# Query evictions inside the tiles, a later search, and state-space tables begun during the gated layer

## What was changed

In the expert layer ScalarE evicts the first half of the next head's query inside tile 1 and the second half inside tile 2; it copies the current query behind the first pair instead of ahead of it; TensorE computes the scores one pair later; VectorE adds up the unit before earlier and begins the search one pair later. In the gated layer `ple_a` the second input and the sigmoids move to other memory, the state-space parameters are loaded there, and VectorE makes one step of the tables of angles behind each of tiles 1 to 6. The exponential and the sines of `ssm_in` move ahead of its first tile.

```diff
 # loads
                     if name == "ple_a":
                         sp.wait_ge(row_used, UNITS * TOPK - 4)
-                        sp.dma_start(pT, A["p_ple_a"]).then_inc(p_loaded, 16)
+                        sp.dma_start(pT_a, A["p_ple_a"]).then_inc(p_loaded, 16)
+                        stream(name, ahead=True)
+                        sp.dma_start(spar, A["ssm_par"]).then_inc(ssm_loaded, 16)
+                        ...
+                        sp.dma_start(sbc, A["ssm_bc"]).then_inc(ssm_loaded, 16)
...
                 if name == "ssm_in":
-                    stream(name, ahead=True)
-                    sp.wait_ge(stage_done, after(before))
-                    ...
+                    stream(name)
 # TensorE, between the pairs of a unit
-                            if i == 0 and not (last and T >= 2):
+                            if i == 1 and not (last and T >= 2):
                                 scores(n + 2, T % 2, h + (T + 2) // NT)
 # ScalarE, experts
-                def queries(h):
-                    for half in range(2):
-                        ac.wait_ge(q_mm, h * 2 + (half + 1))
-                        ac.activation(qT[:, half, :], banks[6 + half][:, :], ACT.Copy).then_inc(q_ev, 1)
+                def query_half(h, half):
                     ac.drain()
+                    ac.wait_ge(q_mm, h * 2 + (half + 1))
+                    ac.activation(qT[:, half, :], banks[6 + half][:, :], ACT.Copy).then_inc(q_ev, 1)
 
                 def head(h, last=False):
                     for T in range(NT):
                         n = h * NT + T
-                        if not (last and T >= 2):
-                            query(n + 2, T % 2, (T + 2) % NT)
                         for i in range(TOPK // PAIR):
                             weights(n, T % 2, i)
                             diags(n, T % 2, i)
+                            if i == 0 and T == 2 and not last:
+                                query_half(h + 1, 1)
+                                ac.drain()
+                            if i == 0 and not (last and T >= 2):
+                                query(n + 2, T % 2, (T + 2) % NT)
+                            if i == 2 and T == 1 and not last:
+                                query_half(h + 1, 0)
                         if not (last and T >= 2):
                             exps(n + 2, T % 2)
-                        if T == 1 and not last:
-                            ac.drain()
-                            queries(h + 1)
 # ScalarE, ssm_in (the first exponential, of dt, moves into ple_a)
-                ac.wait_ge(ssm_loaded, 64)
-                ac.activation(small[:, 0, :], spar[:, 2, :], ACT.Exp).then_inc(prep, 1)
-
                 for n in range(KT):
-                    if n == NBANK:
+                    if n == 0:
                         ac.wait_ge(prep, 2)
                         ac.activation(bigM, bigM, ACT.Exp)
                         ac.activation(AI, bigP, ACT.Sin)
 # VectorE, experts: unit()
                     dots(n, par, T, 1)
+                    if not first:
+                        add_up(n - 1, 1 - par, (T - 1) % NT, fresh)
+                    weigh(n, par, 1)
+                    dots(n, par, T, 2)
+                    weigh(n, par, 2)
                     if top_next:
                         key_best(n + 2)
-                    weigh(n, par, 1)
-                    dots(n, par, T, 2)
-                    if not first:
-                        add_up(n - 1, 1 - par, (T - 1) % NT, fresh)
-                    weigh(n, par, 2)
                     dots(n, par, T, 3)
 # VectorE, ple_a: one step behind the tile n (reduce_step is one operation of the old reduce_angle)
+            def angle_step(n):
+                if n == 1:
+                    ve.wait_ge(ssm_loaded, 64)
+                    ve.wait_ge(prep, 1)
+                    ve.tensor_tensor(ld, lr, dt, ALU.mult)
+                    ve.tensor_tensor(th, li, dt, ALU.mult)
+                    ...
+                    for i in range(5):
+                        reduce_step(th, tmp, i)
+                elif n == 2:
+                    powers = kpow.unsqueeze(1).broadcast_to(G16)
+                    ve.tensor_tensor(bigP, each(th, 2 * CH), powers, ALU.mult)
+                    ve.tensor_tensor(bigM, each(ld, 2 * CH), powers, ALU.mult)
+                    ve.drain()
+                elif n == 3:
+                    reduce_step(bigP, bigN, 0)
+                elif n == 4:
+                    reduce_step(bigP, bigN, 1)
+                    reduce_step(bigP, bigN, 2)
+                elif n == 5:
+                    reduce_step(bigP, bigN, 3)
+                elif n == 6:
+                    reduce_step(bigP, bigN, 4)
+                    ve.tensor_copy(th8, bigP[:, :, 2 * CH - 1])
+                    ve.drain().then_inc(prep, 1)
...
+                    if name == "ple_a":
+                        angle_step(n)
 # VectorE, ssm_in: the same operations go, angles(0) stays
-                reduce_angle(th, tmp)
-                ...
-                reduce_angle(bigP, bigN)
-                ve.tensor_copy(th8, bigP[:, :, 2 * CH - 1])
-                ve.drain().then_inc(prep, 1)
                 if stage("ssm"):
+                    ve.drain()
                     angles(0)
                 ve.wait_ge(prep, 3)
```

More of the change, by code:

```diff
@@ L268, in build @@
         ps = parts_of(R, 3072, 2, SEQ)
+        pT_a, ps_a, sg_a = view(Z, 6144, 2, SEQ), parts_of(Z, 7168, 2, SEQ), view(Z, 0, 2, SEQ)
         p_loaded, sg_ready, p_split = sem("p_loaded"), sem("sg_ready"), sem("p_split")
@@ L437, in _ @@
                         sp.wait_ge(row_used, UNITS * TOPK - 4)
-                        sp.dma_start(pT, A["p_ple_a"]).then_inc(p_loaded, 16)
+                        sp.dma_start(pT_a, A["p_ple_a"]).then_inc(p_loaded, 16)
+                        stream(name, ahead=True)
+                        sp.dma_start(spar, A["ssm_par"]).then_inc(ssm_loaded, 16)
+                        sp.dma_start(kpow, A["ssm_k"]).then_inc(ssm_loaded, 16)
+                        sp.dma_start(jnum, A["ssm_j"]).then_inc(ssm_loaded, 16)
+                        sp.dma_start(sbc, A["ssm_bc"]).then_inc(ssm_loaded, 16)
                     if name == "ple0":
@@ L443, in _ @@
                         sp.dma_start(lamv, A["lam"]).then_inc(kv_loaded, 16)
+                    stream(name, rest=(name == "ple_a"))
+                if name == "ssm_in":
                     stream(name)
-                if name == "ssm_in":
-                    stream(name, ahead=True)
-                    sp.wait_ge(stage_done, after(before))
[L448 to L452, removed]
                     for n in range(KT):
@@ L599, in paired @@
                             pe.wait_ge(p_split, PLES.index(name) + 1)
-                        product(banks[(2 * u + 1) % NBANK], u % NSPLIT, KT, 2, ps, first_of_slab=False)\
-                            .then_inc(mm_done, 1)
+                        product(banks[(2 * u + 1) % NBANK], u % NSPLIT, KT, 2, ps_a if name == "ple_a" else ps,
+                                first_of_slab=False).then_inc(mm_done, 1)
             def halves(name, x, ready, base):
@@ L1125, in p_high @@
                 for i in range(2):
-                    ac.activation(ps[:, i, 0, :], pT[:, i, :], ACT.Copy).then_inc(p_hi, 1)
+                    to, of = (ps_a, pT_a) if name == "ple_a" else (ps, pT)
+                    ac.activation(to[:, i, 0, :], of[:, i, :], ACT.Copy).then_inc(p_hi, 1)
             def norm_root(i):
@@ L1345, in sigmoids @@
                         ac.wait_ge(evac_done, used(t0 + 2 * n - 3))
-                    ac.activation(sg[:, n % 2, :], banks[t % NBANK][:, :], ACT.Sigmoid)\
+                    ac.activation((sg_a if name == "ple_a" else sg)[:, n % 2, :], banks[t % NBANK][:, :], ACT.Sigmoid)\
                       .then_inc(sg_ready, 1)
@@ L1359, in ple @@
                     high_parts(name, xs)
+                    ac.wait_ge(ssm_loaded, 64)
+                    ac.activation(small[:, 0, :], spar[:, 2, :], ACT.Exp).then_inc(prep, 1)
                 sigmoids(name, 0, then)
@@ L1684, in p_low @@
                     ve.wait_ge(p_hi, 2 * PLES.index(name) + i + 1)
-                    ve.tensor_tensor(low(ps[:, i, 1, :]), pT[:, i, :], ps[:, i, 0, :], ALU.subtract)
+                    to, of = (ps_a, pT_a) if name == "ple_a" else (ps, pT)
+                    ve.tensor_tensor(low(to[:, i, 1, :]), of[:, i, :], to[:, i, 0, :], ALU.subtract)
                 ve.drain().then_inc(p_split, 1)
@@ L2026, in _, with each, reduce_step @@
                 barrier(ve, "peer")
+            dt, ld, th, fr, fi, den, nr, ab, th8, decay8, tmp = [small[:, i, :] for i in range(11)]
+            lr, li = spar[:, 0, :], spar[:, 1, :]
+            G16 = [P, GROUPS, 2 * CH]
+            def each(x, n):
+                return x.unsqueeze(2).broadcast_to([P, GROUPS, n])
+            def reduce_step(x, n, i):
+                if i == 0:
```

(22 more changed lines are left out.)

## What the kernel has to compute

```python
def peer(x, w_q, sub_keys, expert_u, expert_v):      # 8 heads, 16 experts a head out of 16384
    q = nf @ w_q                                      # per head two halves of 128
    v1, i1 = top_k(q1 . k1, 16); v2, i2 = top_k(q2 . k2, 16)
    vals, ci = top_k((v1[:, None] + v2[None, :]).reshape(t, 8, 256), 16)
    idx = i1[ci // 16] * 128 + i2[ci % 16]
    gates = softmax(vals)
    act = gelu(einsum("td,tkd->tk", x, expert_u[idx])) * gates
    return einsum("tk,tkd->td", act, expert_v[idx])

# first block, behind its mixer
h = h + peer(rmsnorm(h, g_ffn), ...)
gate = sigmoid(rmsnorm(h, g_ple) @ w_pg)              # the gated layer, "ple_a"
h = h + (p @ w_pe) * gate
x = rmsnorm(h, g_final)
# second block, its first layer
def s5_mixer(h, ...):                                 # 64 groups of 16 channels, 64 states
    u = h @ w_in                                      # "ssm_in"
    dt = exp(log_dt); mag = exp(lr * dt)
    ab_r = mag * cos(li * dt); ab_i = mag * sin(li * dt)   # tables of powers of a
    ...                                               # scan over time, read-out, gelu, GLU
```

## The kernel as it stood

| What | Value |
|---|---|
| Time, median of 3 runs | 3081.12 us (3079.4 to 3084.45) |
| Profiled execution, its own time / its span | 3067.4 us / 3065.6 us |
| Busy: PE, DVE, POOL, ACT | 87%, 64%, 55%, 26% |
| Mean granted TensorE clock | 0.954 |
| Gathers of the expert layer | 512, together 536.90 MB |
| First rows of the chain of waits | DMA of the gathers 20%; POOLq L2401 13%, POOLq L2399 12% |

### Its profile

How to read it: one execution, slowest core, us unless ns; L and a number is a source line. 1 busy time by engine, 2 the same in 40 slices (tenths; PEclk the granted TensorE clock), 3 DMA queues, 4 the chain that set the end, 5 groups by cost and what they waited for, 6 DMA issues and landing times.

```text
span 3065.6 us, 32225 instructions
## 1 busy us (share of the span) xinstructions
PE 2676.4 (87%) x9687; PEld 1228.3 (40%) x9802; DVE 1961.7 (64%) x3902; ACT 799.3 (26%) x1744; POOL 1682.3 (55%) x1018
## 2 busy tenths in 40 slices
PE   7988888888888888878778689999999977999999
PEld 3343333333333333333333574444444434444444
DVE  7847777777676777777657783566335676466523
ACT  2322222222222222222223341222112256222201
POOL 5544443444443544444445776777776620677776
PEclk9999999999999999999989789999999997999999
DMA  4229999999999999999942212333332310233332
GB/s 137 69 93 422 421 416 405 421 388 421 393 422 404 410 421 412 416 405 421 384 157 91 83 55 84 95 103 108 111 101 76 123 36 1 76 103 100 117 102 79
DMA packets 133096, 696.13 MB, mean 227 GB/s; under 512 B 29867, under 2 KB 31180, under 8 KB 67052
## 3 DMA queue, kind: packets, MB, share of 16 engines
q0 software_dynamic: 73728, 536.90, 42.5%
q1 hardware_dynamic: 59244, 157.74, 15.9%
HBM read 686.72 MB, written 7.86 MB: 227 GB/s over the span
## 4 chain that ended last, share of the span: by engine, by line
POOLq 28%; PE 21%; DMA 20%; issue 19%; DVE 8%; ACT 2%; POOL 1%; DVEq 1%; SPq 0%; ACTq 0%
DMA R<-expert_uv_dram,idx 20%; POOLq L2401 13%; POOLq L2399 12%; PE bank L750 10%; PE bank L524 9%; DVE R L1925 3%; POOLq L2443 1%; POOLq L2441 1%; POOL R L2437 1%; ACT Z L1282 1%; DVE R L1937 0%; POOL R L2426 0%; PE bank L762 0%; DVE R L1853 0%; DVE ti L1855 0%
## 5 line engine op out<-in xcount | busy, mean ns | idle before, releaser
L750 PE MATMUL bank<-R,Z 128*128 128x512 f32 x2048 | 992.8, 632 | 228.4 <-ACT Z L1282 198.5
L524 PE MATMUL bank<-R 128*128 128x512 f16 (+1 forms) x4519 | 1019.1, 383 | 36.7 <-DVE R L1658 10.2
L2426 POOL DMA_INDIRECT R<-expert_uv_dram,idx x512 | 592.3, 1157 | 753.4 <-PE bank L750 701.6
L2398 POOL TENSOR_TENSOR R<-wring,beat 128x1024 f16<-128x1024 f32 (+2 forms) x226 | 460.5, 2038 | 548.2 <-PE bank L524 501.5
L1925 DVE SCALAR_TENSOR_TENSOR R<-R 128x1024 f32<-128x1024 f32 x512 | 621.1, 1222 | 185.7 <-DMA R<-expert_uv_dram,idx 185.1
L750 PEld LDWEIGHTS bank<-R,Z 128*128 128x128 f32 x2048 | 391.5, 199 | 801.7 <-issue 469.3
L524 PEld LDWEIGHTS bank<-R 128*128 128x128 f16 (+1 forms) x4608 | 448.6, 98 | 604.6 <-issue 44.1
L2400 POOL TENSOR_TENSOR R<-wring,R 128x1024 bf16<-128x1024 f32 (+2 forms) x226 | 525.1, 2323 | 40.4 <-issue 7.5
L1282 ACT ACTIVATE Z<-consts,R 128x128 f32<-128x128 f32 x512 | 177.8, 394 | 414.7 <-DVE R L1937 409.0
L524 PE MATMUL bank<-Z,R 128*128 128x512 f16 (+1 forms) x1034 | 227.1, 379 | 2.7 <-POOLq L2401 1.5
L1275 ACT ACTIVATE R<-R 128x2 f32<-128x2 f32 x256 | 52.1, 203 | 553.3 <-DVEq L1927 553.0
(11 more groups left out here) (310 smaller groups left out, 2391.6 us busy)
## 6 DMA issues: line engine op xcount, KB each, us to landing
wring<-up_dram SPq DMA_DIRECT2D x88, 512.0 KB, 3.5
wring<-down_dram SPq DMA_DIRECT2D x32, 704.0 KB, 4.1
wring<-ple_dram SPq DMA_DIRECT2D x16, 640.0 KB, 3.8
wring<-w_in_dram SPq DMA_DIRECT2D x18, 512.0 KB, 3.5
Z<-w_q_dram SPq DMA_DIRECT2D x16, 512.0 KB, 7.9
R<-expert_uv_dram,idx POOLq DMA_INDIRECT x512, 11.9
wring<-glu_dram SPq DMA_DIRECT2D x16, 512.0 KB, 3.6
wring<-ple_a_dram SPq DMA_DIRECT2D x8, 640.0 KB, 5.4
```

The costliest lines, as they stand in the source:

```text
L524: mm = pe.matmul(bank[:, :], low(w) if i else w, low(v) if j else v, start=(start and c == 0 and p == 0), stop=(stop and c == n - 1 and p ...
L750: mm = pe.matmul(banks[2 * par + c][:, :], diag[:, k % 4, :], pairs[:, slot, 1, c * SEQ:(c + 1) * SEQ], start=(k == 0), stop=(k == TOPK - 1))
L2398: po.tensor_tensor(wsp[:, slot, 0, 0:w], src, one.broadcast_to([P, w]), ALU.mult)
L2426: po.indirect_dma_start(pairs[:, slot, :, :].rearrange("p a b -> p (a b)"), None, A["expert_uv"], bass.IndirectOffsetOnAxis(idx[:, n % 2, ...
```

## A guess before measuring

Gathers were taken to pace the expert layer, and GpSimd's matrices, after its wait for the tables, the state-space layer. Gains of 20 + 14 - 2 = 32 us gave 3049 us, range 3036 to 3067 us.

## Timing with the edit

Change in run time: -0.37%.

The changed kernel took 3063.24 us (median of 20 executions, 3051.29 to 3082.29), the kernel before 3078.7 us (20 executions, 3062.3 to 3089.33). The ratio is 0.9963, with a 95% interval of 0.9947 to 0.9979: faster by 15.5 us by the medians, by 11.4 us by the ratio (0.0037 x 3078.7). The profiled execution after took 3051.29 us (span 3049.5) and is the shortest of the 20.

The account below looks back on a forecast made before the run.

Parts of the forecast that it names:

- The expert layer was forecast at 20 us: Expert layer: with query evictions inside the tiles, most of about 28 us of lost transfer returns, some 20 us.
- the ring of eight buffers: Expert layer: the gathers' eight buffers can cover a delay of a few microseconds, so most lost transfer returns.
- the dips of the page: Expert layer: seven drops in the forty transfer slices, read as together about 28 us short of 422 GB/s.
- The dip behind the eviction: Expert layer: two 10 us stretches behind a head's query eviction, at 352 and 250 GB/s, lose 1.7 and 4.1 us.
- The tables were forecast at 14 us: Before the state-space matrices: about 14 of the 15.1 us that GpSimd waits for the tables come off.
- this is more than the wait: VectorE's moved steps, 23.2 us, exceed GpSimd's 15.1 us wait, so the tables should be ready before the split ends.
- The gated layer was charged 2 us: Gated layer: TensorE paces tiles, VectorE idles over 3 us in each; steps mostly fit, 2 us off for slower splits.
- The way to the other side: Evictions hold ScalarE as before, VectorE waits some 1 us in each of 32 units, steps cancel the tables' saving: 3095 us.

## Review

### Why the prediction was right in direction and two to three times too large

Forecast were 3049 us and a gain of 32 us; measured were 3063.24 us, a gain of 15.5 us by the medians and of 11.4 us by the ratio 0.9963 (0.9947 to 0.9979). Direction and range (3036 to 3067 us) held, the range because it reached down to a gain of 14 us; the size did not hold. The main cause of the gain is the wait of GpSimd for the state-space tables, which fell from 15.12 to 5.60 us; with the tables alone, and the expert layer as before, the kernel took 3066.4 us against 3077.72 (0.9963, 0.9930 to 0.9995). In the two profiled executions, 16.1 us apart, the rest comes from the expert layer, whose gathers take 1306.4 us instead of 1315.0. The times do not show that this part reaches the end: that layer alone, with the old tables, took 3071.14 us against 3078.83 (0.9977, 0.9953 to 1.0000), and the whole change has the same ratio as the tables alone.

A rival of the times stays open. The 20 executions of the changed kernel had a mean granted TensorE clock of 0.958, and 38 executions of the kernel before, made in other series, 0.952; among the 20 a step of 0.006 goes with some 12 us. Whether the change itself raised the clock is not shown. The account of the parts therefore rests on the durations of the stages: in the two profiled executions the time behind the start of the state-space matrices is alike (1363.8 and 1363.5 us), so their difference lies ahead of it, where the parts were measured.

**The expert layer was forecast at 20 us and gave 8.6 in the profiles.** (Against a second execution of the old order, whose gathers took 1311.2 us, it is 4.8.) The step that failed is that moving the evictions gives most of the dips back, because the ring of eight buffers covers a delay of a few microseconds. At the dip near 790 us after the change it did not: TensorE stood idle for 2.6 us, and a few microseconds later 2 us passed at 291 GB/s. The forecast read the dips of the page as 28 us, which is what all slices but the last fall short by; the seven dips alone make 25. The dip behind the eviction did go (352 and 250 GB/s became 426 and 422 in the same two stretches), but the loss of transfer over the layer (the time by which it falls short of 421.5 GB/s) fell only from 31.5 to 22.8 us, as shallower losses came up in other places. With the evictions alone the gathers took 1305.5 us, with the later search alone 1306.4, with both 1306.3: the parts do not add, and behind the first delay that is removed stands the next. About half of the rest hangs on VectorE's search between the pairs, as leaving it out showed: then the gathers took 1294.4 us, and the loss was 11.7 us. The search was moved by the change and not removed, and it stands between the arrival of a gather and the weights from which ScalarE builds the diagonals; without it VectorE was ready and waited for a gather 433 times instead of 219. Leaving out seven of eight of TensorE's query products shortened nothing (1308.0 us), and halving TensorE's weighted sum little (1302.5 us), so neither the queries nor the slow products behind a pause are the main reason. What makes the last 11.7 us of loss without the search stays open.

**The tables were forecast at 14 us and gave 9.5.** It was right that GpSimd's wait ends with the tables, and that the moved steps take 23.2 us out of VectorE's way. The step that failed is that this is more than the wait, so that the tables come before the last split: it took the rest of the tables at the time that it had before, when GpSimd stood idle. Beside GpSimd's splits that rest took 28.3 us instead of 14.4, so that 13.9 of the 23.2 us were spent again; with the splits cut to an eighth it took 15.2 us. The Trainium skill has a rule for this, on the page "SBUF — State Buffer", section "SBUF: two separate sides": VectorE and GpSimd share a pair of ports, and when a VectorE operation needs it (in a two-port mode, or with two inputs in that memory against a GpSimd operation that reads it), whichever starts first holds the pair for a whole instruction while the other is blocked. The trace agrees: a copy of 64 elements in each partition took 2.13 us beside the splits and 0.21 us without, and it ended at 1663.43 us, just behind the split beside it (1663.36). Tables on time would also have brought little more, as far as that kernel shows. With the splits cut GpSimd began its matrices 11.7 us earlier (1673.96 instead of 1685.69 us), but the first scan came only 1.2 us earlier, because TensorE's part of the input layer ran until 1682.8 us and its result was back from memory at 1695.8. (Between 1680 and 1720 us its granted clock was 0.64 and 0.67, against 0.72 and 0.76 in the changed kernel, so a part of this is the clock.) So the forecast's 14 us also left out that this other path ends close behind the tables.

**The gated layer was charged 2 us and cost 0.2** (94.4 against 94.2 us from its first split to the same split of the input layer). That TensorE paces it and VectorE has time to spare in each tile was right.

**The way to the other side**, in which VectorE waits longer for scores that come later, did not happen: between 240 and 1460 us that wait fell from 57.9 to 15.0 us.

### What to carry to other kernels

When work of VectorE is moved so that it runs beside GpSimd instead of while GpSimd waits, take its duration from a stretch where both ran, and not from the one it leaves. Where a ring of buffers closes a loop through several engines, a pause that is taken away gives back only what the next delay in the loop leaves; look for work that still stands between the arrival of a buffer and its release, and ask whether it was removed or only moved. Where single executions spread by a per cent, compare the durations of the stages first, and time the parts separately.

### What the runs showed of the hardware that was not expected

The time of one and the same kernel goes with its mean granted TensorE clock. Of the 20 executions after, the shortest (3051.29 us) had 0.962 and the longest (3082.29 us) 0.951; the correlation over the 20 is -0.90. The levels show by stage: from the first to the last scan of the state-space layer 95.3 us passed in the kernel after and 101.1 us in the kernel with the new expert layer and the old tables, at granted clocks of 0.96 and 0.87 between 1720 and 1800 us. Kernels with the old tables (95.2 us in the kernel before, 100.1 with the later search alone) and with the new ones (95.3 us, and 105.0 with half of the weighted sum) are found on either side, so this difference of 6 us in one stage is not a part of the change.

In the expert layer TensorE fell to its lower clock (0.60 and 0.54 in slices of 2 us, that is about 1.2 GHz for most of them) directly behind a slice in which it had stood idle, and eight products then took 5.36 us, against 3.60 us just before and after.
